# Block AV as three whole-array passes over rounded parts and rests; Pool makes the rests

## The diff under test

AV is no longer multiplied as fp32 in strips. ScalarE copies the 128 token columns (`xc_hi`, in `own_high`) and each AV unit (`w_hi` slots 1 and 2, in `chunk_high`) as fp32r; Pool subtracts these from the originals (`xc_lo_a`, `xc_lo_b`; `w_lo`, in `chunk_low`). TensorE multiplies 128 x 128 by 128 x 512 in three passes for each half. MV's rests (`slice_low`) move from VectorE to Pool. A slot of `raw` with an AV chunk may be loaded again when its rests are made and the sums are added. Pool now issues the late loads (`gf`, `xres`) after all of this, and the probabilities' parts move to slot 0.

```diff
+def late_parts(name, n):
+    return PT_PARTS + 3 * (n // 2) + (n % 2 + 1 if name == "AV" else 3)
...
                     if SPLIT[last]:
                         sp.wait_ge(lo_done, SPLITS[last + 1])
+                    elif UNITS[last][0] == "AV":
+                        sp.wait_ge(lo_done, late_parts(*UNITS[last]))
...
+            def chunk_low(n):                                    # Pool
+                u = AT["AV", n]
+                pool.wait_ge(hi_done, late_parts("AV", n))
...
+                G.tensor_tensor(low, w, f32(hi), ALU.subtract).then_inc(lo_done, 1)
+
+            def slice_low(c):                                    # Pool
...
+                G.tensor_tensor(low, src, f32(hi), ALU.subtract).then_inc(lo_done, 1)
...
+            pool.wait_ge(sem("x_hi"), KT + 1)
+            for part, low in enumerate((xc_lo_a, xc_lo_b)):
+                four = slice(part * KT // 2, (part + 1) * KT // 2)
+                G.tensor_tensor(low[:, :, :], xo[:, four, :], f32(xc_hi[:, four, :]), ALU.subtract).then_inc(sem("x_lo"), 1)
+            pool.wait_ge(lo_done, PT_PARTS)
+            for n in range(2):
+                chunk_low(n)
             pool.wait_ge(sem("rows_done"), TURNS + KT // 2)
...
+            for c in range(KT // 2):
+                slice_low(c)
+                if c < KT // 2 - 1:
+                    chunk_low(2 * c + 2)
+                    chunk_low(2 * c + 3)
...
+            def own_high():                                      # ScalarE, behind PB 3
+                act.wait_ge(sem("p_turned"), 1)
+                A(xc_hi[:, :, :], xo[:, :, :], ACT.Copy).then_inc(sem("x_hi"), 1)
+
+            def chunk_high(n):                                   # ScalarE
+                u = AT["AV", n]
+                act.wait_ge(w_loaded[u // 2 % RAW_SLOTS], 16 * (u // 2 // RAW_SLOTS + 1))
+                if n < 2:
+                    act.wait_ge(unit_done, AT["MK", KT - 1] + 1)
+                else:
+                    act.wait_ge(unit_done, AT["AV", n - 2] + 1)
...
+                A(w_hi[:, 1 + n % 2, :].rearrange("p (h c) -> p h c", h=2), w, ACT.Copy).then_inc(hi_done, 1)
...
+                if name == "PB" and n == 5:
+                    chunk_high(0)
+                    chunk_high(1)
                 if name == "AV" and n % 2:
                     slice_high(n // 2)
+                    if n < KT - 1:
+                        chunk_high(n + 1)
+                        chunk_high(n + 2)
...
             def chunk_rows(n):                                   # TensorE
...
                 if start:
                     pe.wait_ge(sem("rows_read"), TURNS + KT // 2)
-                for half in range(2):
-                    ins = sample_rows(4 + half, slice(0, HALF), [xo[:, n, q * REP:(q + 1) * REP] for q in range(STRIPS)],
-                                      [w[:, half, :]] * STRIPS, start, stop)
+                    pe.wait_ge(sem("x_lo"), KT + 2)
+                pe.wait_ge(lo_done, late_parts("AV", n))
+                for part, (x, w) in enumerate(((xc_lo, hi), (xc_hi[:, n, :], hi), (xc_hi[:, n, :], low))):
+                    for half in range(2):
+                        ins = MM(ps[:, 4 + half, :], x, w[:, half * HALF:(half + 1) * HALF], start=start and part == 0, stop=stop and part == 2,
+                                 skip_group_check=True)
...
-            def slice_low(c):                                    # VectorE
...
-                if name == "MV" and n % 2 == 0:
-                    slice_low(n // 2)
```

More of the change, by code:

```diff
@@ L84 @@
 RAW_SLOTS, UNIT_SLOTS, AHEAD = 7, 3, 4
+PT_PARTS = SPLITS[NUNITS] + MT
+def late_parts(name, n):
+    return PT_PARTS + 3 * (n // 2) + (n % 2 + 1 if name == "AV" else 3)
 ROW_SUMMED = ("BZ", "CZ", "V", "GB", "AZ", "AU", "PB", "AV", "GC", "GA", "PC")
@@ L176, in bass_rows_step @@
         M_B = 4 * D + AH * OWN
-        ((mkv,), (_, rows_hi, _, bias, gate_left, _), (xg_hi, xg_lo)) = overlay(
+        ((mkv,), (_, rows_hi, _, bias, gate_left, xc_hi, xc_lo_a, _), (xg_hi, xg_lo)) = overlay(
             [("mkv", [P, 2 * KT * XW], F32)],
             [("ahead_rows_hi", [P, 2 * D], F32), ("rows_hi", [P, MT, D], F32R), ("ahead_bias", [P, M_B - 4 * D], F32), ("bias", [P, QW], F32R), ("gate_left", [P, 2, 3, P], F32R),
-             ("behind_bias", [P, 2 * KT * XW - M_B - D], F32)],
+             ("xc_hi", [P, KT, P], F32R), ("xc_lo_a", [P, KT // 2, P], F32R), ("behind_xc", [P, 2 * KT * XW - M_B - D - 3 * KT // 2 * P], F32)],
             [("xg_hi", [P, KT, XW], F32R), ("xg_lo", [P, KT, XW], F32R)])
@@ L243, in bass_rows_step @@
         GPARTS = 3 * 2 * RANK
-        ((turned,), (early, wgd_parts)) = overlay(
-            [("turned", [P, 2, WIDE], F32)], [("early", [P, 1672], F32), ("wgd_parts", [P, KT, 2 * RANK], F32R)])
+        ((turned,), (xc_lo_b, _), (early, wgd_parts)) = overlay(
+            [("turned", [P, 2, WIDE], F32)], [("xc_lo_b", [P, KT // 2, P], F32R), ("behind_xc_lo", [P, 2 * WIDE - KT // 2 * P], F32)],
+            [("early", [P, 1672], F32), ("wgd_parts", [P, KT, 2 * RANK], F32R)])
         up = early[0:GPARTS, 0:HALF]
@@ L261, in bass_rows_step @@
         msum, rstdm = pt[:, 0:MEM], pt[:, MEM:2 * MEM]
-        pt_hi, pt_lo = (p[:, 1, 0:MT * MEM].rearrange("p (m x) -> p m x", m=MT) for p in (w_hi, w_lo))
+        pt_hi, pt_lo = (p[:, 0, 0:MT * MEM].rearrange("p (m x) -> p m x", m=MT) for p in (w_hi, w_lo))
         own_turned, mv_own = pt[:, 0:MEM], piece(cqt, 0, (MT, P))
@@ L374, in to_strips @@
                                    row[:, q * QW:(q + 1) * QW].broadcast_to([REP, QW])).then_inc(sem(loaded), 16)
+            def chunk_low(n):
+                u = AT["AV", n]
+                pool.wait_ge(hi_done, late_parts("AV", n))
+                w = raw[:, u // 2 % RAW_SLOTS, :].rearrange("p (h k c) -> p h k c", h=2, c=HALF)[:, :, n % 2, :]
+                hi, low = (p[:, 1 + n % 2, :].rearrange("p (h c) -> p h c", h=2) for p in (w_hi, w_lo))
+                G.tensor_tensor(low, w, f32(hi), ALU.subtract).then_inc(lo_done, 1)
+            def slice_low(c):
+                u = AT["MV", 2 * c]
+                pool.wait_ge(hi_done, late_parts("MV", 2 * c))
+                src = raw[:, u // 2 % RAW_SLOTS, 0:UNIT].rearrange("p (k c) -> p k c", k=2)[:, :, 0:P]
+                hi, low = (p[:, 0, c * 2 * P:(c + 1) * 2 * P].rearrange("p (k c) -> p k c", k=2) for p in (w_hi, w_lo))
+                G.tensor_tensor(low, src, f32(hi), ALU.subtract).then_inc(lo_done, 1)
             pool.wait_ge(sem("prm_loaded"), 16)
@@ L583, in weighed_out @@
                     sem("rows_read"), 1)
+            def own_high():
[8 more added lines that the diff above has]
+                    act.wait_ge(unit_done, AT["AV", n - 2] + 1)
+                w = raw[:, u // 2 % RAW_SLOTS, :].rearrange("p (h k c) -> p h k c", h=2, c=HALF)[:, :, n % 2, :]
+                A(w_hi[:, 1 + n % 2, :].rearrange("p (h c) -> p h c", h=2), w, ACT.Copy).then_inc(hi_done, 1)
             def slice_high(c):
@@ L686, in hooks @@
                     turned_out(turned[:, 1, :], "branch_ready")
+                for pair in WEIGHED.get((name, n), ()):
+                    weighed_out(pair)
+                if name == "PB" and n == 5:
+                    chunk_high(0)
+                    chunk_high(1)
                 if name == "AV" and n % 2:
                     slice_high(n // 2)
+                    if n < KT - 1:
+                        chunk_high(n + 1)
+                        chunk_high(n + 2)
                 if name == "GC" and n == 7:
@@ L698, in hooks @@
                     probabilities_out()
-                for pair in WEIGHED.get((name, n), ()):
-                    weighed_out(pair)
+                    own_high()
                 if name == "GA" and n == 2:
@@ L1012, in memory_rows @@
                                 [w[:, half, j * CD:(j + 1) * CD] for half in range(2)], start and j == 0, stop)
-                pe.wait_ge(lo_done, SPLITS[NUNITS] + MT + n // 2 + 1)
+                pe.wait_ge(lo_done, late_parts("MV", n))
                 return three(ps[:, 1, 0:MEM], [p[:, 0, n * P:(n + 1) * P] for p in (w_hi, w_lo)], [p[:, n, :] for p in (mem_hi, mem_lo)],
@@ L1017, in chunk_rows @@
             def chunk_rows(n):
-                u = AT["AV", n]
-                w = raw[:, u // 2 % RAW_SLOTS, :].rearrange("p (h k c) -> p h k c", h=2, c=HALF)[:, :, n % 2, :]
+                hi, low = (p[:, 1 + n % 2, :] for p in (w_hi, w_lo))
+                xc_lo = (xc_lo_a, xc_lo_b)[n // (KT // 2)][:, n % (KT // 2), :]
                 start, stop = n == 0, n == KT - 1
@@ L1535, in probabilities_low @@
                                            op1=ALU.subtract).then_inc(lo_done, 1)
-            def slice_low(c):
[L1539 to L1543, removed]
             def last_merge(part):
```

## The program it belongs to

```python
h = rmsnorm(x, g_norm)
a_u, a_v, a_z, b_q, ..., gl = split_proj(h, w_in)
a_u, a_v = gelu(a_u), gelu(a_v)
vn = layernorm(a_v, ln_v_g, ln_v_b)
out_a = a_u * spatial_mix(vn, w_s, b_s) * silu(a_z)
mk, mv = split(rmsnorm(mem, g_mem) @ w_mem_kv)
out_c = cross_attn(c_q, mk, mv) * silu(c_z)
x = x + (sum of sigmoid(gl) * (out_a, out_b, out_c) @ w_branch) @ w_out
```

## Where the time went without the edit

| | |
|---|---|
| time, median of 3 runs | 290.12 us (289.93 to 291.94) |
| profiled execution: span of the slowest core | 289.2 us |
| spans of the eight cores | 285.6 to 289.2 us |
| PE busy | 278.2 us (96%), 2726 matmuls |
| DVE busy | 196.8 us (68%) |
| ACT busy | 107.7 us (37%) |
| POOL busy | 42.5 us (15%), 78 instructions |
| DMA | 84.28 MB, mean 291 GB/s |
| AV's matmuls (L811, raw and xo, 128x512) | 128 instructions, 17.8 us, 193.9 to 229.2 us |
| chain that ended last | PE 78%, DMA 17%, DVE 2%, issue 1%, ACT 1% |

### Its profile

One profiled execution on the slowest core, in us unless ns is written; L12 is line 12 of the kernel. 1 busy time (PEld: TensorE's weight loads), 2 busy tenths in 40 slices (PEclk: granted clock), 3 DMA queues, 4 the chain that ended last, 5 costly groups with the idle time before them and its releaser, 6 DMA issues.

```text
span 289.2 us, 6357 instructions; the slowest of 8 cores (285.6 to 289.2 us)
## 1 busy us (share of the span) xinstructions
PE 278.2 (96%) x2726; PEld 168.1 (58%) x2726; DVE 196.8 (68%) x275; ACT 107.7 (37%) x182; POOL 42.5 (15%) x78
## 2 busy tenths in 40 slices
PE   8699999999999979899999999999999999999993
PEld 8699987333568845576594843643333343445551
DVE  0476803989985687999977259977955259894313
ACT  2568032889422286520618442150000144310022
POOL 0378006404020050101000000045000000000000
PEclk9998899988899998998999998998888899888897
DMA  6999999999999999999996574999999999999701
GB/s 146 275 349 324 307 273 319 228 345 340 338 312 307 343 328 331 343 359 317 341 315 242 219 261 152 308 331 313 310 361 339 337 346 314 311 302 341 290 2 37
DMA packets 21060, 84.28 MB, mean 291 GB/s; under 512 B 2636, under 2 KB 2680, under 8 KB 18984
## 3 DMA queue, kind: packets, MB, share of 16 engines
q1 hardware_dynamic: 17768, 73.57, 78.1%
q0 software_dynamic: 3184, 10.18, 11.0%
q10 hardware_dynamic: 80, 0.13, 0.1%
HBM read 82.75 MB, written 1.12 MB: 290 GB/s over the span
## 4 chain that ended last, share of the span: by engine, by line
PE 78%; DMA 17%; DVE 2%; issue 1%; ACT 1%; SPq 0%; DVEq 0%; ACTq 0%
PE ps L803 35%; PE ps L791 21%; PE ps L811 13%; DMA raw<-in_w_V 10%; DMA raw<-in_w_MK 4%; DMA ra<-in_xt 3%; PE ps L1215 1%; PE ps L1083 1%; PE ps L1060 1%; PE ps L1167 1%; PE ps L1310 1%; PE ps L850 0%; DVE mkv L1394 0%; DVE early L1394 0%; DVE ra L1394 0%
## 5 line engine op out<-in xcount | busy, mean ns | idle before, releaser
L803 PE MATMUL ps<-raw,xo 128*32 128x512 f32 (+1 forms) x576 | 74.9, 619 | 0.7 <-ACT mkv L667 0.7
L1394 DVE SCALAR_TENSOR_TENSOR ra<-raw,xs,ra 128x1024 f32<-128x1024 f32 x32 | 41.1, 1283 | 7.1 <-DMA raw<-in_w_GC 4.7
L803 PE MATMUL ps<-raw,turned 128*32 128x256 f32 (+1 forms) x384 | 35.9, 504 | 0.0
L803 PEld LDWEIGHTS ps<-raw,xo 128*32 128x32 f32 x576 | 17.0, 114 | 23.1 <-issue 18.4
L791 PE MATMUL ps<-mem_lo,w_hi 128*128 128x256 f32 x72 | 22.6, 313 | 0.2 <-DVE w_lo L1543 0.2
L1394 DVE SCALAR_TENSOR_TENSOR early<-raw,xs,early 128x1024 f32<-128x1024 f32 x14 | 18.0, 1284 | 6.4 <-DMA raw<-in_w_V 5.6
L803 PEld LDWEIGHTS ps<-raw,turned 128*32 128x32 f32 x384 | 13.2, 119 | 15.3 <-issue 8.5
L1359 DVE TENSOR_TENSOR w_lo<-raw,w_hi 128x1024 fp32r<-128x1024 f32 x12 | 14.6, 1220 | 10.6 <-ACT w_hi L470 10.6
L791 PE MATMUL ps<-mem_hi,w_lo 128*128 128x256 f32 x72 | 20.9, 290 | 0.0
L791 PE MATMUL ps<-mem_hi,w_hi 128*128 128x256 f32 x72 | 20.9, 290 | 0.0
L803 PE MATMUL ps<-raw,mkv 128*32 128x256 f32 (+1 forms) x320 | 19.6, 391 | 0.6 <-ACT mkv L537 0.6
(11 more groups left out here) (329 smaller groups left out, 483.1 us busy)
## 6 DMA issues: line engine op xcount, KB each, us to landing
raw<-in_w_BZ SPq DMA_DIRECT2D x4, 1024.0 KB, 36.0
raw<-in_w_CQ SPq DMA_DIRECT2D x4, 1024.0 KB, 17.3
raw<-in_w_CZ SPq DMA_DIRECT2D x4, 1024.0 KB, 17.1
raw<-in_w_V SPq DMA_DIRECT2D x4, 1024.0 KB, 25.1
raw<-in_w_GB SPq DMA_DIRECT2D x4, 1024.0 KB, 13.6
raw<-in_w_AZ SPq DMA_DIRECT2D x4, 1024.0 KB, 12.2
raw<-in_w_MK SPq DMA_DIRECT2D x4, 1024.0 KB, 11.3
raw<-in_w_AU SPq DMA_DIRECT2D x4, 1024.0 KB, 8.6
```

The source lines that it names most:

```text
L803: ins = MM(ps[r0:r0 + REP, b, cols], left[half][:, part * REP:(part + 1) * REP], right[half], start=start, stop=stop, skip_group_check=True)
L1394: V.scalar_tensor_tensor(out=sums, in0=w, scalar=x, in1=sums, op0=ALU.mult, op1=ALU.add).then_inc(row_summed, 1)
```

## Expected

TensorE was taken to bound the changed stretch, with the DMA engines full there too. 290.1 us less 2.9 gives 287.2; a little added for waits on rests in the first round makes 287.4 us, range 285.6 to 290.0.

## Timing with the edit

New time over old: 1.0114, so slower.

The changed kernel took 295.38 us (median of 4 runs, 293.14 to 295.96); the kernel before took 290.77 us beside it (289.93 to 291.94). The ratio is 1.0114, 95% interval 1.0058 to 1.0171: slower by some 1%, where 287.4 us was forecast. The ratio is that of the fast runs alone, in which no die lagged behind at a lower clock, so it is not the quotient of the two medians. The profiled execution took 294.89 us; its slowest core, core 3, spans 293.0 us, and the eight cores span 285.2 to 293.0 us. The profiled execution of the kernel before took 291.03 us for its span of 289.2.

A forecast was written before the change was run, and what follows sets the result against it.

The forecast's parts named there:

- Two of Pool's subtractions and a slice: Pool's work in each round of AV, MV and GC: 5.4 to 8.6 us, fitting a 9.1 us round, barely at worst.
- Pool's own price: One 128x1024 subtraction on Pool: 2.2 us by slope or 3.8 us by proportion, from 128x256 and 128x64 operations.
- The tail can come forward by about 3.2 us: End of kernel: the tail can move 3.2 us earlier before TensorE waits for weights, so the 2.9 us saving just fits.
- the slack of one OUT chunk: Weight stream's end: the second OUT chunk lands near 267.2 us and is wanted at 270.4 us.
- Saves some 0.8 us a round: TensorE in AV: passes replace strips, saving 0.8 us a round, 3.1 us in four, less 0.2 for PB's join.
- Twelve whole-array passes: A pair of AV units on TensorE: 12 passes of 512 columns, about 0.26 us each, take 3.1 us instead of 4.20.
- The strongest way to the other side: Pool's subtraction beside busy VectorE takes 5.5 us, a round 12 us, the kernel 295.7 us; slower by over 1%: 0.12.

The follow-up runs named there:

- the three others without them: The changed kernel with Pool subtracting 8 of 512 columns (1.0033), all rests on VectorE (1.0057), or a one-input Pool operation (1.0047); ratios to the kernel before.
- the two kernels with half of each GA chunk: Half of each GA chunk not loaded: in the kernel before, 0.9768; in whole-array AV with Pool subtracting 8 of 512 columns, 0.9809.

## Afterwards

### Why the prediction was wrong

The main cause of the measured 1.1% is that Pool's 128x1024 subtractions hold up VectorE's elementwise work where both read SBUF. VectorE's row sums, 1.28 us each, became up to 3.2 us beside them; VectorE was busy for 9.7, 10.0 and 9.6 of three windows of 10 us, its sums released the slots of the weight ring late, the DMA share on the slowest core fell to 0.61 for 10 us, and the last weights landed late: TensorE waited 6.0 us for PA, PC and OUT chunks that it had not waited for on the slowest core before, and 6.1 us more for Pool and VectorE in the stretch of AV, MV and GC. With AV back in strips and the rounding and Pool's work kept, the kernel was slower than the one before by as much or more (ratio 1.016, 1.0073 to 1.0246); with whole-array AV and Pool's work cut to 8 of 512 columns it was level (1.0033, 0.9994 to 1.0073), on the same chip. In the two kernels with Pool's full subtractions the DMA share from 180 to 240 us, as a mean of the eight cores, was 0.935; in the kernel before and in the three others without them it was 0.98 to 1.00. How the loss divides between the late weights and TensorE's waits for Pool and VectorE stays open. Point by point:

- **Two of Pool's subtractions and a slice, 5.4 to 8.6 us, were held against a round of 9.1 us, and "fit, at the slow end barely": the step that failed.** Pool's own price was right, 2.2 to 3.8 us forecast and 2.38 to 3.36 us measured. But the sum asked only whether Pool could keep pace, and charged nothing to VectorE. In the changed kernel 20 row sums between 188 and 236 us took 38.7 us, where 20 times 1.28 is 25.7. VectorE made 2% of the chain of waits before, but its sums hold the slots, and the slots feed a stream that had no slack.
- **"The tail can come forward by about 3.2 us" before TensorE waits for weights: wrong as well.** It was read from the slack of one OUT chunk on the slowest core, which showed no wait for weights behind AV. With Pool's work cut to 8 of 512 columns TensorE waited 8.6 us for weights, 8.4 of them for GA, PC and PA chunks, which come ahead of OUT. Six of the other cores waited for PA or OUT in the same execution of the kernel before, 0.6 to 2.9 us each. Core 4, which spans 288.7 us, and core 5, which spans 288.8 us, beside 289.2 of the slowest:

```profile
PE ps L803 <- DMA raw<-in_w_PA: 2.9, 2, 2.1
```

```profile
PE ps L803 <- DMA raw<-in_w_PA: 2.6, 3, 1.2
```

  On those cores the stream already held TensorE up, within 0.5 us of the slowest; they could not come down by 3 us, whatever TensorE saved. Leaving 2.1 MB out of the loads of the kernel before, and nothing else, made it 2.3% faster (ratio 0.9768, 0.9686 to 0.985) on another chip; on a third, on dies granted more than 0.965 throughout, the slowest core went from 288.1 to 283.5 us (medians of 10 and 3 dies).
- **"Saves some 0.8 us a round": the size came out larger, and mostly for another reason.** Without Pool's work a round of AV, MV and GC takes 7.89 us instead of 9.91, 2.0 us less. The forecast set strips at a granted clock of 0.81 (4.20 us a pair) against passes priced from a stretch at 1.00, so it mixed two clocks. Twelve whole-array passes do take 2.97 us, near the 3.1 us forecast. But where strips too were granted 1.00, on another chip, the pair took 3.43 us and the round 8.25 us, against 7.90 us with the passes: only 0.35 us of a round is the passes' own, and some 1.65 us goes with the clock. The larger saving only made TensorE wait longer for weights.
- **The strongest way to the other side, Pool's subtraction at 5.5 us and 295.7 us in all:** it named the right resource and nearly the right time (295.38 us measured), for the wrong reason. Pool's operation took 3.0 us on the mean and TensorE waited 2.7 us for it; the one that paid was VectorE.

The rows show it operation by operation. Beside Pool's subtraction, VectorE's operations with two inputs in SBUF and its one-input fp32 scaling took up to 2.5 to 4 times their time (3.2 us where they took 1.28, 2.73 where 0.69, 2.55 where 0.74), and the product with one input in PSUM took its usual 0.41 us. The Trainium skill, SBUF — State Buffer, section "Who interferes with whom", says that VectorE and GpSimd share one pair of SBUF ports, and that a VectorE instruction with two SBUF inputs contends there with a GpSimd instruction that reads SBUF; the trace agrees for the row sums, 3.2 us where they took 1.28. The same section calls that shared pair "an exclusive lock". With a one-input operation of 3.1 us on Pool, which reads SBUF as well, the row sums took 1.50 us on the mean and 2.12 us at most, so that run shows no block for the whole of Pool's operation; the measurement decides.

### What to carry to other kernels

Before work with two inputs in SBUF is moved to Pool, price it on VectorE as well: add Pool's busy time to VectorE's in that stretch, as a cautious estimate, and if the sum is near the stretch's length, ask what VectorE's operations release. When the DMA engines are full for the whole second half, read TensorE's waits for weights on every core and not only on the slowest: if cores within half a microsecond of it already wait, expect a saving on TensorE to turn into waiting. Before a saving is priced from two rows, check that both were granted the same clock. Where the stream sets the end, the bytes and the moment at which slots come free are the lever: half a megabyte less in each of four chunks gave 2.3% on one chip, while three rounds of 2 us less on TensorE gave nothing on another.

### What the hardware showed that was not expected

- Two back-to-back 128x1024 subtractions on Pool took 6.12 us from 211.22 us on beside a busy VectorE. The shortest of them takes 2.38 us, so that is 1.36 us more than two, about one row sum of 1.28 us; the row sums beside them took 3.2 us each, 1.9 us more than alone.
- Pool's 128x256 product took 0.61 us when VectorE was idle (at 11.84 us in the kernel before) and 1.60 us beside one of VectorE's subtractions (at 15.66 us), but 0.64 us beside another of its operations (at 13.09 us); the mean of 0.949 us, from which the prediction took Pool's price, mixes such cases.
- The granted clock was 0.81 in AV, MV and GC with fp32 strips on the slowest core of the kernel before. It is no mean of the two levels (1.2 and 2.4 GHz) there: it was 0.81 in each microsecond from 203 to 213 us, and the 128 matmul instructions of AV took 697 to 702 ns each. In the same stretch of the changed kernel, with whole-array fp32r passes, it was 1.00, the higher level. On one chip, from 195 to 225 us, all eight cores were granted 0.91 to 0.92 with strips and Pool's work, and 1.00 with whole-array passes and hardly any. The strips alone do not bring the lower clock: on yet another chip, with half of each GA chunk left out, all eight cores were granted 1.00 in strips.
- The kernel before was granted 0.90 to 0.92 on one chip; on another the two kernels with half of each GA chunk were granted 0.98 to 0.99.
